# Delta-net inverse levels: the plain inverse as a TensorE transpose of the updated transposed inverse

## The chip, the cores and the metric

The kernel runs on one core of one Trainium2 chip. The metric is the device time of one execution in microseconds, here the median of three runs. A core has TensorE (PE, with its weight loads shown apart as PEld), VectorE (DVE), ScalarE (ACT), GpSimd (POOL) and SyncE (SP), each with a queue of its own that is worked off in order. They wait for each other by semaphores.

## What is computed

One inference step of a two-layer hybrid decoder: a recurrent layer (RG-LRU channels beside gated delta-net heads), an attention layer with top-k keys, an MLP behind each. The change lies in the gated delta net of the first layer: 4 heads of 128 x 128 state, 1024 prompt tokens, and 32 sample tokens. Per chunk and head the reference solves a unit lower triangular system:

```python
lmat = jnp.where(strict, jnp.einsum('bhnid,bhnjd->bhnij', kb, k) * decay, 0.0)
amat = lmat + jnp.eye(C, dtype=f32)
rhs = jnp.concatenate([v * beta[..., None], kb * jnp.exp(gc)[..., None]], axis=-1)
sol = lax.linalg.triangular_solve(amat, rhs, left_side=True, lower=True, unit_diagonal=True)
```

and then goes through the chunks one after the other with the state: `vnew = u_i - w_i S`, `o = qg_i S + a_i vnew`, `S = S gl_i + kd_i^T vnew`.

## The kernel before

The kernel takes the prompt in 8 chunks of 128 tokens (QB = 8) and all 32 sample tokens as a ninth block. It does not solve the system but makes the inverse of `amat` explicitly, in 4 heads at once, by doubling: the inverses of the diagonal blocks of size 2, 4, ... 128. It holds the inverse X twice, plain (`xi`) and transposed (`xti`), 128 x 4 x 128 f32 each. Block size 2 comes from masks (`first_xt`, `first_x` on VectorE). Six levels (LEVELS = 6, l = 0 to 5) follow for each chunk, each made of these steps:

- `level_y` (TensorE, line 1426): the product Y of the off-diagonal part `lo{l}` and `xti`, to PSUM bank 3. The `lo` parts are cut out of `lm` by GpSimd (line 1234).
- `y_copy` (ScalarE, line 1789): bank 3 to `yy` in SBUF.
- `level_x` (TensorE): line 1441, the product of `xi` and `yy` to bank 5, the update of the transposed inverse; then line 1445, for levels 0 to 4, the product of `yy` and `xi` to bank 4, the update of the plain inverse.
- `level_xt` (VectorE, line 2133): `xti` = `xti` minus bank 5. `level_xi` (VectorE, line 2142): `xi` = `xi` minus bank 4.

The next level's `level_y` needs `xti` only; the next `level_x` needs `yy` and `xi`. Each engine's order is written out by hand. TensorE's loop over the chunks c, with the steps of the next chunk (c + 1) and of the chunk before (c - 1) put between the levels:

```python
level_y(c, 0); key_state(c - 1); gates(c + 1); level_x(c, 0); level_y(c, 1); betas(c + 1); new_values(c - 1)
level_x(c, 1); level_y(c, 2); keys_t(c + 1); outputs(c - 1); level_x(c, 2); level_y(c, 3)
values_t(c + 1); key_key(c + 1); state_step(c - 1); level_x(c, 3); level_y(c, 4); lower(c + 1)
level_x(c, 4); level_y(c, 5); key_query(c + 1); level_x(c, 5)
```

VectorE's order in the same loop (lines 2167 to 2190): right side of c - 1; then `level_xt`, `level_xi` of level 0; `decay` (next chunk, line 2065); level 1's pair; `key_gate` (2076, 2078); level 2's pair; `decay_beta` and `query_gate`; level 3's pair; `lower_t` (2100) and `first_xt` (2115, 2116); level 4's pair; `state` of c - 1 (2155) and `first_x` (2122, 2123); `level_xt` of level 5; `attention` (2106). Four of these matter to TensorE's queue: `lower` (line 1415, four transposes) waits for `lower_t`; the first `level_x` of a chunk waits for `first_x` and for the last `level_xt` of the chunk before; `level_y(c + 1, 0)` waits for `first_xt` and the `lo` parts; `key_state` waits for `state`.

An fp32 product of one 128x128 tile by 128 columns appears in the trace as two matmul records with two weight loads, a transpose of it as one of each; a step for 4 heads is thus 8 or 4 records. In the text a chunk's "level l" runs from `level_y(c, l)` on; the update that precedes it is that of level l - 1.

Of the kernel before, what the change touches and what calls it, by code (L numbers as in the profile page):

```python
# [19 lines left out]
ALU = mybir.AluOpType  # L20
# [10 lines left out]
QB = SEQ // P  # L31
# [6 lines left out]
DN_H = 4  # L38
# [19 lines left out]
LEVELS = 6  # L58
# [127 lines left out]
def build(nc, A, O):  # L186

    ctx = ExitStack()
    with ctx:
# [3 lines left out]
        def at(name, shape, dt, off):  # L193
            return nc.alloc_sbuf_tensor_at(name, shape, dt, offset=base + off)
# [16 lines left out]
        ident = at("ident", [P, P], F32, S0 + ROW)  # L211
# [51 lines left out]
        dn = {}  # L263
        for k, n in enumerate(names):
            dn.setdefault(n, []).append(at(f"dn_{n}_{k}", [P, DN_H, P], F32, G0 + HB * k))
        dn = {n: tiles if len(tiles) > 1 else tiles[0] for n, tiles in dn.items()}
# [21 lines left out]
        def quad(bank):  # L288
            return ps[:, bank, :].rearrange("p (h n) -> p h n", h=4)
# [957 lines left out]
        def _(pe):  # L1247
# [13 lines left out]
            for k in range(2 * (QB + 1)):  # L1261
                t, half = k // 2, k % 2
                w = P if t < QB else SMP
# [57 lines left out]
            for m in range(RT):  # L1321
                for g in range(2):
                    if m > 0:
                        pe.wait_ge(S["ri_read"], 2 * (m - 1) + g + 1)
                    for t, (c0, n) in enumerate(CUTS512):
                        mm = pe.matmul(ps[:, 3 * g + t, 0:n], wax[:, g, m, :], xr[:, m, c0:c0 + n], start=True, stop=True)
# [31 lines left out]
            def span_of(c):  # L1358
                return (c * P, P) if c < QB else (SEQ, SMP)

            def gates(c):
                t0, w = span_of(c)
                if c:
                    pe.wait_ge(S["lm_r"], c)
                    pe.wait_ge(S["lt_r"], c)
                pe.transpose(ps[0:w, 2, 0:P], rows[:, t0:t0 + w], ident[:, :]).then_inc(S["pe_col"], 1)
                for h in range(DN_H):
                    mm = pe.matmul(quad(0)[:, h, 0:w], cst[:, C_SELG + h, :], rows[:, t0:t0 + w], start=True, stop=True)
                mm.then_inc(S["pe_bc"], 1)

            def betas(c):
                t0, w = span_of(c)
                if c:
                    pe.wait_ge(S["attn_r"], c)
                for h in range(DN_H):
                    mm = pe.matmul(quad(1)[:, h, 0:w], cst[:, C_SELB + h, :], rows[:, t0:t0 + w], start=True, stop=True)
                mm.then_inc(S["pe_bcb"], 1)

            def keys_t(c):
                t0, w = span_of(c)  # L1380
                pe.wait_ge(S["cols_r"], c + 1)
                for h in range(DN_H):
                    mm = pe.transpose(quad(2)[0:w, h, :], qkvz[:, 4 + h, t0:t0 + w], ident[:, :])
                mm.then_inc(S["pe_kt"], 1)

            def values_t(c):
                t0, w = span_of(c)
                pe.wait_ge(S["kd_r"], c + 1)
                for h in range(DN_H):
                    mm = pe.transpose(quad(2)[0:w, h, :], qkvz[:, 8 + h, t0:t0 + w], ident[:, :])  # L1390
                mm.then_inc(S["pe_vt"], 1)
# [10 lines left out]
            def key_query(c):  # L1402
                t0, w = span_of(c)
                pe.wait_ge(S["decb_r"], c + 1)
                for h in range(DN_H):
                    mm = pe.matmul(quad(1)[0:w, h, 0:w], qkvz[:, 4 + h, t0:t0 + w], qkvz[:, h, t0:t0 + w],
                                   start=True, stop=True)
                mm.then_inc(S["pe_qk"], 1)

            def lower(c):  # L1410
                _, w = span_of(c)
                pe.wait_ge(S["vb_r"], c + 1)
                pe.wait_ge(S["lt_r"], c + 1)
                for h in range(DN_H):
                    mm = pe.transpose(quad(2)[0:w, h, 0:w], dn["lt"][0:w, h, 0:w], ident[0:w, 0:w])
                mm.then_inc(S["pe_l"], 1)

            def level_y(c, l):
                _, w = span_of(c)
                pe.wait_ge(S["lo_r"], c * LEVELS + l + 1)  # L1420
                if l:
                    pe.wait_ge(S["x_sb"], c * LEVELS + l)
                else:
                    pe.wait_ge(S["xt0_r"], c + 1)
                for h in range(DN_H):
                    mm = pe.matmul(quad(3)[0:w, h, 0:w], dn[f"lo{l}"][c % 2][0:w, h, 0:w], dn["xti"][c % 2][0:w, h, 0:w],  # L1426
                                   start=True, stop=True)
                mm.then_inc(S["pe_y"], 1)

            def level_x(c, l):  # L1430
                _, w = span_of(c)
                pe.wait_ge(S["y_sb"], c * LEVELS + l + 1)
                if l:
                    pe.wait_ge(S["xi_sb"], c * (LEVELS - 1) + l)
                else:
                    pe.wait_ge(S["x0_r"], c + 1)
                    if c:
                        pe.wait_ge(S["x_sb"], c * LEVELS)
                xi = dn["xi"][c % 2]
                for h in range(DN_H):  # L1440
                    mm = pe.matmul(quad(5)[0:w, h, 0:w], xi[0:w, h, 0:w], dn["yy"][0:w, h, 0:w], start=True, stop=True)  # L1441
                mm.then_inc(S["pe_x"], 1)
                if l < LEVELS - 1 and c < QB:
                    for h in range(DN_H):
                        mm = pe.matmul(quad(4)[0:w, h, 0:w], dn["yy"][0:w, h, 0:w], xi[0:w, h, 0:w], start=True, stop=True)  # L1445
                    mm.then_inc(S["pe_xi"], 1)

            def key_state(c):
                pe.wait_ge(S["kbg_r"], c + 1)
                if c:  # L1450
                    pe.wait_ge(S["st_r"], c)
                    pe.wait_ge(S["o_st"], c)
                for h in range(DN_H):
                    mm = pe.matmul(quad(6)[:, h, :], dn["kbg"][c % 2][:, h, :], dn["st"][:, h, :], start=True, stop=True)
                mm.then_inc(S["pe_ks"], 1)

            def new_values(c):
                pe.wait_ge(S["rr_r"], c + 1)
                pe.wait_ge(S["x_sb"], (c + 1) * LEVELS)
                for h in range(DN_H):  # L1460
                    mm = pe.matmul(quad(7)[:, h, :], dn["xti"][c % 2][:, h, :], dn["rr"][:, h, :], start=True, stop=True)
                mm.then_inc(S["pe_vn"], 1)
# [10 lines left out]
            def state_step(c):  # L1473
                pe.wait_ge(S["kd_r"], c + 1)
                for h in range(DN_H):
                    mm = pe.matmul(quad(7)[:, h, :], dn["kd"][c % 3][:, h, :], dn["vn"][:, h, :], start=True, stop=True)
                mm.then_inc(S["pe_ds"], 1)
# [8 lines left out]
            for c in range(QB):  # L1486
                level_y(c, 0)
                if c:
                    key_state(c - 1)
                gates(c + 1)  # L1490
                level_x(c, 0)
                level_y(c, 1)
                betas(c + 1)
                if c:
                    new_values(c - 1)
                level_x(c, 1)
                level_y(c, 2)
                keys_t(c + 1)
                if c:
                    outputs(c - 1)  # L1500
                level_x(c, 2)
                level_y(c, 3)
                values_t(c + 1)
                key_key(c + 1)
                if c:
                    state_step(c - 1)
                level_x(c, 3)
                level_y(c, 4)
                lower(c + 1)
                level_x(c, 4)  # L1510
                level_y(c, 5)
                key_query(c + 1)
                level_x(c, 5)

# [9 lines left out]
            w = SMP  # L1524
# [15 lines left out]
            for h in range(DN_H):  # L1540
                mm = pe.transpose(quad(1)[0:w, h, :], ks_s[:, h, 0, :], ident[:, :])
# [3 lines left out]
            for h in range(DN_H):  # L1545
                mm = pe.matmul(quad(1)[0:w, h, :], dn["xti"][QB % 2][0:w, h, 0:w], dn["rr"][0:w, h, :], start=True, stop=True)
# [3 lines left out]
            for h in range(DN_H):  # L1550
                mm = pe.matmul(quad(2)[:, h, 0:w], dn["vn"][0:w, h, :], dn["attn"][QB % 2][0:w, h, 0:w], start=True, stop=True)
# [3 lines left out]
            for b in range(DEC_BATCH):  # L1555
# [3 lines left out]
                for h in range(DN_H):  # L1559
                    mm = pe.matmul(quad(4 + b % 4)[:, h, :], kdm[0:w, b, h, :], dn["vn"][0:w, h, :], start=True, stop=True)  # L1560
# [323 lines left out]
        def _(dve):  # L1884
# [9 lines left out]
            for k in range(1, 2 * (QB + 1), 2):  # L1894
                t = k // 2
                w = P if t < QB else SMP
# [85 lines left out]
            e, w, lw, d, z, o = tmp4  # L1982
# [152 lines left out]
            def level_xi(c, l):  # L2135
                xi = dn["xi"][c % 2][:, :, :]
                dve.wait_ge(S["pe_xi"], c * (LEVELS - 1) + l + 1)
                if l:
                    dve.wait_ge(S["xi_sb"], c * (LEVELS - 1) + l)
                else:  # L2140
                    dve.wait_ge(S["x0_r"], c + 1)
                dve.tensor_tensor(xi, xi, quad(4), ALU.subtract).then_inc(S["xi_sb"], 1)

            def right_side(c):
                dve.wait_ge(S["vb_r"], c + 1)
# [45 lines left out]
            w = SMP  # L2191
# [127 lines left out]
```

## Time and profile before

| | |
|---|---|
| runs | 3517.77, 3520.88, 3520.67 us; median 3520.67 |
| profiled execution | 3520.2 us, span from first to last instruction 3518.4 |
| TensorE busy | 3022.9 us (86%), weight loads 2746.5 (78%) |
| VectorE / ScalarE / GpSimd busy | 1344.2 (38%) / 742.6 (21%) / 922.1 (26%) |
| mean granted TensorE clock | 0.898 |
| chunk loop with the changed lines | about 490 to 701 us of the span |

Most of the span is the two MLPs, whose products (line 1301) the change does not touch. A busy share says how much an engine had to do, not which engine's work ended last at a given step; that is seen in the timeline, where a row gives the start, the length, the engine, the line, and in brackets how long the engine had been idle before and who released it. Matmul ends in the trace are modelled; the starts of the weight loads (PEld) show best when TensorE takes up a group. Rows whose engine was never idle carry no bracket.

### The profile page before, as it was taken

Reading aid. Unit: us, or ns where it says so; the run is one execution under the profiler, and the core shown is the slowest. Engines: PE = TensorE matmul, PEld = TensorE weight load, DVE = VectorE, ACT = ScalarE, POOL = GpSimd, SP = SyncE. Lnnn points to the kernel's source line nnn. Section 1 sums busy time; section 2 is a strip of 40 time slices with the busy share of each in tenths; the row PEclk is TensorE's granted clock in tenths of the full one; section 3 lists DMA queues with packets and bytes.
Section 4 is the critical chain, followed back from the end, with each engine's and each line's share of the span. In section 5 each row is a group of like instructions: output and inputs, shape, how many; then the busy total and the mean of one; then the engine's idle time right before and its main releaser. Section 6 shows DMA issues by size and latency. Waiting matters only on the chain.

```text
span 3518.4 us, 44240 instructions
## 1 busy us (share of the span) xinstructions
PE 3022.9 (86%) x17455; PEld 2746.5 (78%) x17464; DVE 1344.2 (38%) x1829; ACT 742.6 (21%) x1144; POOL 922.1 (26%) x561
## 2 busy tenths in 40 slices
PE   6999389969899999999998900689889999999996
PEld 5999169949899999999994300344579999999996
DVE  6641556643422222225111588753124322222225
ACT  3320523320200000002001465233211100000001
POOL 2433012213233434343330100000003333333331
PEclk8999679959999999999996755699769999999998
DMA  4110000011111111112211110000321111111111
GB/s 137 42 48 21 33 25 1 2 58 63 31 45 45 48 45 45 48 45 73 66 40 46 30 36 0 1 24 10 106 72 42 37 43 41 44 45 45 45 45 64
DMA packets 237206, 152.71 MB, mean 43 GB/s; under 512 B 21243, under 2 KB 232884, under 8 KB 236169
## 3 DMA queue, kind: packets, MB, share of 16 engines
q1 hardware_dynamic: 226000, 121.17, 12.1%
q10 hardware_dynamic: 11116, 30.33, 2.4%
q8 instruction: 57, 0.93, 0.1%
q14 instruction: 33, 0.27, 0.0%
HBM read 133.46 MB, written 18.01 MB: 43 GB/s over the span
## 4 chain that ended last, share of the span: by engine, by line
PE 71%; DVE 10%; ACT 4%; issue 2%; ACTq 0%; DVEq 0%; DMA 0%
PE ps L1301 52%; ACT junk L822 2%; PE ps L651 2%; PE ps L720 2%; PE ps L684 1%; PE ps L1441 1%; DVE sc L951 1%; PE ps L1426 1%; PE ps L1350 1%; PE ps L1445 1%; DVE hl L2273 1%; PE ps L753 1%; PE ps L622 1%; PE ps L608 1%; PE ps L1341 1%
## 5 line engine op out<-in xcount | busy, mean ns | idle before, releaser
L1196 POOL TENSOR_TENSOR w_hi<-w_raw,ones 128x512 fp32r<-128x512 f32 (+1 forms) x250 | 370.5, 1482 | 2226.6 <-PE ps L1301 1975.5
L1301 PE MATMUL ps<-xh,w_hi 128*128 128x352 f32 x2928 | 638.8, 326 | 59.1 <-DVE xl L2224 20.7
L1301 PE MATMUL ps<-xh,w_lo 128*128 128x352 f32 x2928 | 634.6, 324 | 0.0
L1301 PE MATMUL ps<-xl,w_hi 128*128 128x352 f32 x2928 | 634.6, 325 | 0.0
L1301 PEld LDWEIGHTS ps<-xh,w_hi 128*128 128x128 f32 x2928 | 502.7, 190 | 63.7 <-issue 59.9
L1301 PEld LDWEIGHTS ps<-xh,w_lo 128*128 128x128 f32 x2928 | 506.3, 189 | 0.0
L1301 PEld LDWEIGHTS ps<-xl,w_hi 128*128 128x128 f32 x2928 | 501.2, 189 | 0.0
L1199 POOL TENSOR_TENSOR w_lo<-w_raw,w_hi 128x512 fp32r<-128x512 f32 (+1 forms) x250 | 481.0, 1924 | 19.6
L2289 DVE TENSOR_TENSOR x<-x,ps 128x1056 f32<-128x1056 f32 x128 | 160.5, 1254 | 501.7 <-PE ps L1301 501.7
L1301 PE MATMUL ps<-hh,w_hi 128*128 128x352 f32 x1536 | 333.0, 325 | 13.7 <-DVE hl L2273 13.7
L1865 ACT ACTIVATE hs<-hu 128x1056 f32<-128x1056 f32 x64 | 69.7, 1089 | 1253.3 <-DVE hu L2265 1253.3
L1301 PE MATMUL ps<-hh,w_lo 128*128 128x352 f32 x1536 | 331.1, 323 | 0.0
L1301 PE MATMUL ps<-hl,w_hi 128*128 128x352 f32 x1536 | 330.4, 323 | 0.0
L2265 DVE SCALAR_TENSOR_TENSOR hu<-ps,rstd 128x1056 f32<-128x1056 f32 x64 | 80.5, 1258 | 560.6 <-PE ps L1301 560.1
L651 PE MATMUL ps<-oq 128*128 128x512 f32 (+3 forms) x192 | 92.8, 578 | 216.8 <-DVEq L335 180.1
L1301 PEld LDWEIGHTS ps<-hh,w_hi 128*128 128x128 f32 x1536 | 260.8, 189 | 17.9 <-ACT hh L1867 17.9
L1301 PEld LDWEIGHTS ps<-hh,w_lo 128*128 128x128 f32 x1536 | 263.3, 188 | 0.0
L1301 PEld LDWEIGHTS ps<-hl,w_hi 128*128 128x128 f32 x1536 | 261.0, 188 | 0.0
L651 PEld LDWEIGHTS ps<-oq 128*128 128x128 f32 x192 | 39.6, 227 | 253.7 <-DVEq L335 180.9
L1234 POOL TENSOR_TENSOR dn_lo<-dn_lm,cst 128x512 f32<-128x512 f32 (+1 forms) x49 | 67.4, 1409 | 206.2 <-ACT dn_lm L1784 206.2
L2273 DVE TENSOR_TENSOR hl<-hs,hh 128x1056 fp32r<-128x1056 f32 x64 | 115.1, 1809 | 7.2 <-DVE hu L2265 5.2
L977 DVE TENSOR_SCALAR_CACHE_REDUCE junk<-sc,trial 128x384 f32<-128x384 f32 (+4 forms) x130 | 98.7, 815 | 1.1
(364 smaller groups left out, 3025.2 us busy)
## 6 DMA issues: line engine op xcount, KB each, us to landing
w_raw<-in_w_up SPq DMA_DIRECT2D x64, 512.0 KB, 4.0
w_raw<-in_w_down SPq DMA_DIRECT2D x128, 256.0 KB, 2.7
w_raw<-in_w_in_rec SPq DMA_DIRECT2D x24, 512.0 KB, 3.9
x_spill<-x ACTq DMA_DIRECT2D x2, 4224.0 KB, 12.3
x<-x_spill ACTq DMA_DIRECT2D x4, 2112.0 KB, 7.7
w_raw<-in_w_in_att SPq DMA_DIRECT2D x16, 512.0 KB, 3.7
kpg<-in_cache_k SPq DMA_DIRECT2D x64, 128.0 KB, 2.0
vpg<-in_cache_v SPq DMA_DIRECT2D x64, 128.0 KB, 2.0
```

Source lines behind the costliest of these rows:

```text
L651: pe.matmul(ps[:, bank, 0:cn], oq[:, GRP * kv + g, i * P:(i + 1) * P], oq[:, 8 + kv, c0:c0 + cn], start=True, stop=False, skip_group_check ...
L720: pe.matmul(out, vpg[b % 4][:, p, kv * P:(kv + 1) * P], pt_s[:, p, 32 * q4:32 * q4 + 16], start=p == 0, stop=False)
L822: ins = act.activation(junk[0:pn, junk_off[q]:junk_off[q] + w], s, ACT.Sign, scale=-1.0, bias=trial[0:pn, q:q + 1].bitcast(F32), accum_out ...
L977: own.did(dve.tensor_scalar(junk[0:pn, junk_off[q]:junk_off[q] + w], s, lim, 0.0, op, ALU.add, accum_out=cnt[0:pn, q:q + 1]))
L1196: pool.tensor_tensor(w_hi[:, j % 2, 0:n], w_raw[:, j % 2, 0:n], ones[:, 0:1].to_broadcast([P, n]), ALU.mult).then_inc(w_hi_done, 1)
L1199: pool.tensor_tensor(w_lo[:, j % 2, 0:n], w_raw[:, j % 2, 0:n], w_hi[:, j % 2, 0:n].bitcast(F32), ALU.subtract).then_inc(w_split, 1)
L1234: pool.tensor_tensor(dn[f"lo{l}"][c % 2][0:w, :, 0:w], dn["lm"][0:w, :, 0:w], cst[0:w, C_LEVEL + l:C_LEVEL + l + 1, 0:w].to_broadcast([w, ...
L1301: mm = pe.matmul(ps[:, 3 * (j % 2) + t, 0:n], w[:, j % 2, k * P:(k + 1) * P], r[:, k, c0:c0 + n], start=(k == 0 and p == 0), stop=(k == kt ...
L1865: act.activation(hs[:, q % 2, :], hu[:, q % 2, :], ACT.Square).then_inc(S["hsq_r"], 1)
L2265: dve.scalar_tensor_tensor(hu[:, q % 2, :].rearrange("p (a t) -> p a t", a=3), set_view(first + q, 0, 3)[:, :, 0:352], 0.0, r3, ALU.max, A ...
L2273: dve.tensor_tensor(hl[:, q - 1, :], hs[:, (q - 1) % 2, :], hh[:, q - 1, :].bitcast(F32), ALU.subtract)\
L2289: dve.tensor_tensor(xm, xm, set_view(j, 0, 3)[:, :, 0:352], ALU.add).then_inc(set_free, 1)
```

## The change

The product `yy` x `xi` of line 1445 and its subtraction are gone. In their place a new TensorE step `level_t(c, l)`, for l = 1 to 5, stands right behind `level_y(c, l)`: it transposes the updated `xti` into bank 4, and VectorE copies the bank into `xi`. `level_xi` keeps its place in VectorE's order and waits for the same semaphore.

```diff
@@ TensorE @@
                 mm.then_inc(S["pe_x"], 1)
-                if l < LEVELS - 1 and c < QB:
-                    for h in range(DN_H):
-                        mm = pe.matmul(quad(4)[0:w, h, 0:w], dn["yy"][0:w, h, 0:w], xi[0:w, h, 0:w], start=True, stop=True)
-                    mm.then_inc(S["pe_xi"], 1)
+
+            def level_t(c, l):
+                pe.wait_ge(S["x_sb"], c * LEVELS + l)
+                if c * (LEVELS - 1) + l > 1:
+                    pe.wait_ge(S["xi_sb"], c * (LEVELS - 1) + l - 1)
+                for h in range(DN_H):
+                    mm = pe.transpose(quad(4)[:, h, :], dn["xti"][c % 2][:, h, :], ident[:, :])
+                mm.then_inc(S["pe_xi"], 1)
...
                 level_x(c, 0)
                 level_y(c, 1)
+                level_t(c, 1)
                 betas(c + 1)
...
                 level_x(c, 1)
                 level_y(c, 2)
+                level_t(c, 2)
                 keys_t(c + 1)
...
                 level_y(c, 3)
+                level_t(c, 3)
                 values_t(c + 1)
...
                 level_y(c, 4)
+                level_t(c, 4)
                 lower(c + 1)
                 level_x(c, 4)
                 level_y(c, 5)
+                level_t(c, 5)
                 key_query(c + 1)
                 level_x(c, 5)
@@ VectorE, level_xi @@
-                dve.tensor_tensor(xi, xi, quad(4), ALU.subtract).then_inc(S["xi_sb"], 1)
+                dve.tensor_copy(xi, quad(4)).then_inc(S["xi_sb"], 1)
```

## Rows read from the trace of the kernel before

**Rows 1.** Stretch busy times: length, five engines (PE, PEld, DVE, ACT, POOL), clock, DMA.

```profile
490.00:701.00 211.00, 205.88 (x1753) 197.34 (x1754) 142.85 (x240) 69.82 (x166) 67.06 (x49) 1.00 0.01 1
```

**Rows 2.** Timeline of chunk 4, levels 1 and 2: start, length, engine, line.

```profile
601.03 0.97 PEld L1441 LDWEIGHTS ps<-dn_yy,dn_xi 128*128 128x128 f32 x8
...
601.92 0.97 PEld L1445 LDWEIGHTS ps<-dn_xi,dn_yy 128*128 128x128 f32 x8
...
602.23 0.69 DVE L2133 TENSOR_TENSOR dn_xti<-dn_xti,ps 128x512 f32<-128x512 f32 x1 [2.07 <-PE ps L1441]
603.04 0.97 PEld L1426 LDWEIGHTS ps<-dn_xti,dn_lo 128*128 128x128 f32 x8
...
603.13 0.69 DVE L2142 TENSOR_TENSOR dn_xi<-dn_xi,ps 128x512 f32<-128x512 f32 x1 [0.20 <-PE ps L1445]
...
603.92 0.47 PEld L1383 LDWEIGHTS ps<-ident,qkvz 128*128 128x128 f32 x4
...
604.36 0.30 PEld L1469 LDWEIGHTS ps<-dn_qg,dn_st 128*128 128x128 f32 x2
```

**Rows 3.** Groups by line: busy us, mean ns, idle before.

```profile
L1445 PEld LDWEIGHTS ps<-dn_xi,dn_yy 128*128 128x128 f32 x320 | 38.9, 192 | 0.0
L2142 DVE TENSOR_TENSOR dn_xi<-dn_xi,ps 128x512 f32<-128x512 f32 x40 | 27.5, 688 | 8.2 <-PE ps L1445 8.2
...
L1072 DVE COPY ptt<-ps 128x512 f32<-128x512 f32 x16 | 11.1, 691 | 7.5 <-PE ps L678 7.3
```

**Rows 4.** Timeline of chunk 4, level 4, TensorE and VectorE.

```profile
612.47 0.69 DVE L2133 TENSOR_TENSOR dn_xti<-dn_xti,ps 128x512 f32<-128x512 f32 x1 [2.34 <-PE ps L1441]
...
613.97 0.68 DVE L2100 TENSOR_TENSOR dn_lt<-ps,dn_decb 128x512 f32<-128x512 f32 x1
...
614.77 0.42 PEld L1415 LDWEIGHTS ps<-ident,dn_lt 128*128 128x128 f32 x4 [0.52 <-issue]
...
615.15 0.97 PEld L1441 LDWEIGHTS ps<-dn_yy,dn_xi 128*128 128x128 f32 x8
...
615.48 0.69 DVE L2116 TENSOR_TENSOR dn_xti<-dn_xti,cst 128x512 f32<-128x512 f32 x1
...
616.36 0.69 DVE L2133 TENSOR_TENSOR dn_xti<-dn_xti,ps 128x512 f32<-128x512 f32 x1 [0.18 <-PE ps L1441]
```

**Rows 5.** Timeline from level 5 of chunk 3 to chunk 4's first X.

```profile
589.69 8.31 POOL L1234 TENSOR_TENSOR dn_lo<-dn_lm,cst 128x512 f32<-128x512 f32 x6 [18.12 <-ACT dn_lm L1784]
...
589.91 0.69 DVE L2133 TENSOR_TENSOR dn_xti<-dn_xti,ps 128x512 f32<-128x512 f32 x1 [0.18 <-PE ps L1441]
...
590.80 0.69 DVE L2142 TENSOR_TENSOR dn_xi<-dn_xi,ps 128x512 f32<-128x512 f32 x1 [0.21 <-PE ps L1445]
591.41 1.12 DVE L2155 SCALAR_TENSOR_TENSOR dn_st<-dn_st,g_last,ps 128x128 f32<-128x128 f32 x4
...
592.44 1.52 DVE L2122 TENSOR_TENSOR dn_xi<-dn_lm,cst 128x512 f32<-128x512 f32 x1
...
595.56 0.68 DVE L2133 TENSOR_TENSOR dn_xti<-dn_xti,ps 128x512 f32<-128x512 f32 x1
...
596.35 0.97 PEld L1441 LDWEIGHTS ps<-dn_yy,dn_xi 128*128 128x128 f32 x8
```

**Rows 6.** Timeline of chunk 0, level 2: update, then the next X.

```profile
498.71 0.69 DVE L2133 TENSOR_TENSOR dn_xti<-dn_xti,ps 128x512 f32<-128x512 f32 x1 [1.23 <-PE ps L1441]
...
501.36 0.97 PEld L1441 LDWEIGHTS ps<-dn_yy,dn_xi 128*128 128x128 f32 x8 [0.49 <-ACT dn_yy L1789]
```

**Rows 7.** Stretches with transposes alone, their clock; and a product at half clock.

```profile
20.00:30.00 10.00, 8.67 (x64) 8.39 (x62) 6.38 (x11) 4.96 (x9) 0.52 (x1) 1.00 0.06 24
...
3490.00:3500.00 10.00, 1.09 (x4) 0.72 (x4) 9.96 (x8) 0.60 (x1) 0.00 (x0) 0.50 0.00 0
3500.00:3510.00 10.00, 7.60 (x56) 7.60 (x57) 6.67 (x9) 3.58 (x6) 0.00 (x0) 0.72 0.45 180
...
482.06 1.83 PEld L1376 LDWEIGHTS ps<-rows,cst 128*128 128x128 f32 x8
```

## The prediction

> **What bounds the kernel now.** I read the page first (busy shares, then the 40 slices), then the busy times of the stage in which the changed lines run, then its timeline for one whole chunk, and last the durations by line. The changed lines run only in the delta-net chunk loop, in the stretch 490 to 701 us of the span. There TensorE is busy 205.9 of 211 us at a granted clock of 1.00, its weight loads 197.3, VectorE 142.9, ScalarE 69.8 [rows 1]. This looks purely TensorE-bound, and an edit that halves a TensorE product looks like a gain. What the busy share does not say is which wait ends last at each step, so I read one level in the timeline.
>
> I call E the moment at which VectorE has finished updating the transposed inverse (`level_xt`). In chunk 4, level 1 [rows 2]: the X product's weight loads start at 601.03 and need 0.89 (eight loads, the next group follows at 601.92); the product of the plain inverse (line 1445) starts at 601.92; VectorE's update runs 602.23 to 602.92 = E; the next Y product starts at 603.04, that is E + 0.12. Eight loads from 601.92 would have been through at 602.81. So Y waits 0.23 us **for VectorE, not for its place on TensorE**. TensorE's line 1445 sits exactly in the 1.12 us (601.92 to 603.04) in which TensorE has nothing else that it could do. It is cover, and its removal alone moves nothing. This is the main reading.
>
> **The change part by part.** The unit prices first. A four-head fp32 product is eight loads, 0.89 us of TensorE; a four-head transpose is four, 0.47 us from first load to the end of the last and 0.44 us to the next group (603.92 to the group behind it) [rows 2]. The weight loads of line 1445 number 320 at 192 ns: 40 groups of eight (8 chunks, 5 levels) [rows 3].
>
> (1) *Removed: 40 products of line 1445.* Each gives back 0.89 us of TensorE, 35.7 us in all, but every one of them lies between the X product and the next Y, which cannot start before E + 0.12. Gain on the path: 0.
>
> (2) *Added: 40 four-head transposes behind the Y product.* They read what Y reads, so they wait for nothing new, but all that TensorE does afterwards is in order behind them: 0.44 us each where TensorE's order sets the next X, 40 x 0.44 = 17.7 us if this is so everywhere.
>
> (3) *The subtraction becomes a copy.* The subtraction takes 688 ns; a VectorE copy of 128x512 f32 out of PSUM takes 691 ns elsewhere in this trace [rows 3]. No gain. Bounds of this price: 0.69, and 1.64 if beside GpSimd it behaved like `first_x`, whose two operations start at 592.44 and give way at 595.56 while GpSimd runs [rows 5] (1.56 each). That one reads only SBUF; the update of the inverse from PSUM at 590.80 ran beside the same GpSimd work in 0.69, which is the nearer row, so I take 0.69.
>
> (4) *The moved wait.* `level_xi` keeps its place in VectorE's queue, right behind `level_xt`. Before, what it waits for was ready 0.21 us after E (603.13 against 602.92) [rows 2]. Now it is ready only after Y and the transposes: 0.12 + 0.89 + 0.47 + 0.27 = E + 1.75 (the 0.27 is what passes between the last load of a transpose group and its reader, from 0.2 to 0.3 in these rows). So the copy runs E + 1.75 to E + 2.44 and everything queued behind it on VectorE starts at E + 2.36 instead of E + 0.81 (603.13 plus the 0.61 pitch of successive operations, as 590.80 to 591.41 shows [rows 5]): 1.55 us later. Who suffers is to be seen level by level.
>
> *Levels 1 to 3.* Between Y and X lie other products: two of 0.89 at level 1, 2.2 and 2.7 us at levels 2 and 3. The next X is due at the earliest at 0.12 + 0.89 + 0.44 + 1.78 = E + 3.2; the copy is ready at 2.44. Queued behind it are the 1.1 to 1.4 us for the next chunk's gates and decays, done by E + 3.8, and the next update is due at 3.2 + 1.20 = 4.4. Hidden. Cost 0.44 per level, 1.3 us per chunk.
>
> *Level 4.* Behind `level_xi` stands `lower_t` of the next chunk, and TensorE's `lower` waits for that, with X queued behind it. Before: E = 613.16, `lower_t` 613.97, `lower` 614.77, X at 615.15 = E + 1.99, the next update starts 1.21 later [rows 4]. After: `lower_t` E + 2.36 to 3.05, `lower` at 3.17, X at 3.55. That is +1.56 us, and it contains the 0.44 of the transposes. `first_xt` ends 2.20 after `lower_t` starts (613.97 to 616.17), so at 4.56, before the update is due at 4.76: no more on top.
>
> *Level 5 to the next chunk's first X.* Before, VectorE runs without a gap: inverse 590.80, state 591.41, `first_x` 592.44, last update 595.56 to 596.24, and X of the next chunk starts at 596.35 [rows 5], 0.12 behind it. This chain is as long as TensorE's own order there. It now starts 1.55 later, so X starts 1.55 later; TensorE's own order (X5 at E + 2.56, then 0.89 + 0.89 + 0.89 + 1.0) would be ready at E + 6.2 against VectorE's 7.3. +1.55 us. `first_x` stays beside GpSimd's 8.31 us of work (589.69 on) [rows 5], since that moves later with `lower` as well.
>
> Sum per chunk: 3 x 0.44 + 1.56 + 1.55 = **4.43 us** on a chunk of 26.45 (two ends of level 4's update, 590.60 and 617.05 [rows 4, 5]). Chunk 0 has no products of a chunk before: there X waited for ScalarE at E + 1.96 (499.40 to 501.36 [rows 6]) and will wait for the copy at E + 2.56, +0.60 twice; +0.44; +1.56; and without the state step the last one is 6.25 against 5.63, +0.6: 3.8 in all. Chunk 7 prepares the 32-wide sample block, whose steps are short, so its last two levels cost between 0.6 (the copy alone) and 1.55 each; I take 1.0 and 0.6, 2.9 in all. Total 6 x 4.43 + 3.8 + 2.9 = 33.3 us. No later stage touches this. The profiled execution took 3520.2 us (span 3518.4), the median of the runs is 3520.67, 0.5 above. 3520.67 + 33.3 = **3554**.
>
> A rule of the skill speaks for the change: the Trainium skill, Perfetto Trace Analysis, section Transposes, asks that logical transposes use the transpose mode. By the rows a transpose is indeed half a product [rows 2]. By that rule alone the sum would be 40 x 0.45 saved, which is the first rival below.
>
> **The rivals.** *TensorE's order is the bound (faster).* If Y did not have to wait for the update, each level would be 0.89 - 0.44 = 0.45 shorter: 40 x 0.45 = 17.8 us, 3503. For it: 97% busy TensorE [rows 1]. Against: E + 0.12 in the timeline. It decides where the work left behind X lasts longer than VectorE's 0.31 + 0.69 + 0.12; after the edit none is left there.
>
> *VectorE's detour is free.* If `lower_t` and the state step had slack of 1.1 us that I overlook, only the transposes' 0.44 stays at each level: 3520.7 + 17.7 = 3538. For it: VectorE idles 32% of the stage [rows 1]. Against: it idles before `level_xt`, not in the two chains named.
>
> *The copy slows beside GpSimd.* It hits only the copies in the last level, 0.95 x 7 = 6.7 more: 3561.
>
> *The transpose is emitted as a full product* (the change does not do what it says): 40 x 0.45 more, 3572. Against: `lower`'s transposes of the same kind of tile take four loads [rows 4].
>
> *The clock falls.* TensorE's issue share drops from some 94% to (26.45 - 5 x 0.45) / 30.9 = 78%, with gaps of 1.1 us. At the 1.2 GHz level a product's eight loads take 1.83 instead of 0.97 us [rows 7]. If the whole loop ran so, its 24.2 us of TensorE work a chunk would become 48: 8 x (48 - 26) = 180 us more, 3700. Against: stretches with transposes alone were granted 1.00 (20 to 30 us, issue 84%), and one rose from 0.50 to 0.72 on nothing but transposes (3490 to 3510) [rows 7]. The Trainium skill, TensorE: Matmul & The Clock Gate, Part 4: PE-mode transpose, says that transposes do not count as busy for the clock; [rows 7] speak against that here. By it the price of this rival stays the same and only its chance grows.
>
> **How the numbers follow.** The forecast, 3545 to 3562, gets 0.74; the free detour 0.10; the slow copy 0.05; the full-price transpose 0.02; the gain 0.05; the clock 0.04. Predicted is the forecast's 3554. The range goes from the free detour, less 2 for its own scatter, to the slow copy plus 5: 3536 to 3566. It leaves out the gain, the full-price transpose and the clock, 0.11, and some tails. About 0.2%, 7 us, is what a measurement of this kernel can tell from no change. All cases but the gain are slower by more than that; of the gain's 0.05 I give 0.04 to faster and 0.01, with 0.01 of the free detour, to the middle: faster 0.04, same 0.02, slower 0.94.
>
> **What would show it.** In the changed kernel's timeline: Y still starts E + 0.12, now after a gap of 1.1 us on TensorE; the transposes are four loads in 0.44; `level_xi` starts about E + 1.75 and lasts 0.69; `lower` starts near E + 3.2 at level 4; the first X of a chunk about 7.3 after level 4's E; a steady chunk 30.9 us; the clock in the loop 1.00. Wrong would be: Y earlier than E + 0.12, `lower` at its old E + 1.6, a chunk below 28.7 (free detour) or a clock under 1.00.

## The result and the profile after

The changed kernel takes 3552.35 us (median of 4 runs, 3549.14 to 3553.39) against 3520.78 before (4 runs): 31.6 us more, ratio 1.009, interval 1.0072 to 1.0107. The forecast was 3554, 33.3 more. The profiled execution took 3553.4, its span is 3551.6.

The page's row of busy times after the change, and TensorE's busy tenths in 40 slices of the span, first before and then after. TensorE has become less busy and the kernel slower:

```profile
PE 3009.4 (85%) x17304; PEld 2730.9 (77%) x17304; DVE 1332.7 (38%) x1829; ACT 743.5 (21%) x1144; POOL 916.6 (26%) x561
...
PE   6999389969899999999998900689889999999996
...
PE   5999377777999999999998910589879999999996
```

TensorE's busy time falls by 13.5 us against the 3022.9 of before, the span grows by 33.2. In the slices of the loop (sixth to eighth) the digits are now 7, 7, 7 where they were 8, 9, 9; the end of the longer loop reaches into the ninth. The stretch of the loop, in the columns of [rows 1]:

```profile
490.00:733.00 243.00, 190.65 (x1576) 179.13 (x1577) 140.80 (x238) 71.01 (x168) 67.23 (x49) 0.99 0.01 3
```

Of the loop's 211 us before, TensorE was idle in 5; of these 243 it is idle in 52. Of the waits of this stretch, those of VectorE and TensorE that are longest in total name the places (engine and line, who it waited for, us in total, times, longest):

```profile
DVE dn_xi L2151 <- PE ps L1449: 71.0, 40, 2.8
PEld ps L1426 <- issue: 39.2, 38, 1.0
PE ps L1426 <- DVE dn_xti L2142: 34.9, 40, 0.9
DVE dn_xti L2142 <- PE ps L1441: 28.9, 33, 1.9
...
PE ps L1415 <- DVE dn_lt L2109: 12.8, 9, 1.5
```

The first row is VectorE standing still 40 times in front of the copy: 71.0 us, where it waited 8.2 in front of the subtraction [rows 3]. The third is TensorE in front of Y, 40 times 0.87; the second is the same gap seen from the weight loads ("issue" means that the profile names nothing that they waited for). The gap was there before, filled by the product. The last is `lower`, 12.8 us in total and 1.5 at the longest, where it was 2.6 and 0.4 in the kernel before.

Level 4 of chunk 4 in the timeline, to be laid beside [rows 4]:

```profile
632.01 0.69 DVE L2142 TENSOR_TENSOR dn_xti<-dn_xti,ps 128x512 f32<-128x512 f32 x1 [1.23 <-PE ps L1441]
632.82 0.97 PEld L1426 LDWEIGHTS ps<-dn_xti,dn_lo 128*128 128x128 f32 x8 [1.03 <-issue]
...
633.70 0.47 PEld L1449 LDWEIGHTS ps<-ident,dn_xti 128*128 128x128 f32 x4
...
634.45 0.69 DVE L2151 COPY dn_xi<-ps 128x512 f32<-128x512 f32 x1 [1.75 <-PE ps L1449]
635.06 0.68 DVE L2109 TENSOR_TENSOR dn_lt<-ps,dn_decb 128x512 f32<-128x512 f32 x1
...
635.85 0.42 PEld L1415 LDWEIGHTS ps<-ident,dn_lt 128*128 128x128 f32 x4 [1.68 <-issue]
...
636.24 0.97 PEld L1441 LDWEIGHTS ps<-dn_yy,dn_xi 128*128 128x128 f32 x8
```

E is 632.70. Y starts at E + 0.12 after 1.03 us without a weight load; the transposes are four loads; the copy starts at E + 1.75; `lower` at E + 3.15 and X at E + 3.54, where it was E + 1.99. Then level 5 and the next chunk's first X, beside [rows 5]:

```profile
637.44 0.69 DVE L2142 TENSOR_TENSOR dn_xti<-dn_xti,ps 128x512 f32<-128x512 f32 x1 [0.18 <-PE ps L1441]
...
639.88 0.69 DVE L2151 COPY dn_xi<-ps 128x512 f32<-128x512 f32 x1 [1.75 <-PE ps L1449]
640.49 1.11 DVE L2164 SCALAR_TENSOR_TENSOR dn_st<-dn_st,g_last,ps 128x128 f32<-128x128 f32 x4
...
641.52 1.20 DVE L2131 TENSOR_TENSOR dn_xi<-dn_lm,cst 128x512 f32<-128x512 f32 x1
...
644.32 0.68 DVE L2142 TENSOR_TENSOR dn_xti<-dn_xti,ps 128x512 f32<-128x512 f32 x1
...
645.11 0.97 PEld L1441 LDWEIGHTS ps<-dn_yy,dn_xi 128*128 128x128 f32 x8 [0.66 <-issue]
```

The first X comes 6.98 us after E (638.13), where it was 5.75. TensorE stood 0.66 us in front of it, so it is VectorE's chain that sets it.

### The profile page after: what moved, and what is told of

It reads as the page before. It is cut to its first block, busy times and chain, and to the rows that moved or that the text cites. A ratio compares the mean times of both kernels' runs of the same rounds, so it can differ in the third digit from the quotient of the medians.

```text
span 3551.6 us, 43968 instructions
## 1 busy us (share of the span) xinstructions
PE 3009.4 (85%) x17304; PEld 2730.9 (77%) x17304; DVE 1332.7 (38%) x1829; ACT 743.5 (21%) x1144; POOL 916.6 (26%) x561
## 3 DMA queue, kind: packets, MB, share of 16 engines
q1 hardware_dynamic: 226000, 121.17, 11.9%
## 4 chain that ended last, share of the span: by engine, by line
PE 70%; DVE 11%; ACT 4%; issue 2%; DVEq 0%; ACTq 0%; DMA 0%
PE ps L1301 52%; ACT junk L822 2%; PE ps L651 2%; PE ps L720 2%; PE ps L1426 1%; PE ps L684 1%; PE ps L1441 1%; DVE sc L951 1%; PE ps L1350 1%; DVE hl L2282 1%; DVE dn_xti L2142 1%; PE ps L622 1%; PE ps L753 1%; PE ps L608 1%; PE ps L1341 1%
```

## The experiments

Besides the median of the runs I give the time of the chunk loop, from the first to the last `y_copy` on ScalarE in the profiled execution. It is 206.9 us before (492.6 to 699.5) and 239.3 in the changed kernel (494.8 to 734.1), +32.4. The rest of the kernel scatters by several us from run to run, so the loop tells small effects better than the median. It is read from one execution of each kernel; the two of e5's kernel have 199.2 and 199.3.

| kernel | median us (runs) | ratio to before, interval | loop us | loop against before |
|---|---|---|---|---|
| changed kernel | 3552.35 (4) | 1.009, 1.0072 to 1.0107 | 239.3 | +32.4 |
| e1_no_product | 3515.78 (10) | 0.999, 0.9981 to 1.0 | 205.9 | -1.0 |
| e2_transposes_added | 3529.16 (8) | 1.0027, 1.0016 to 1.0038 | 218.9 | +12.0 |
| e3_vector_order | 3550.67 (4) | 1.0078, 1.006 to 1.0096 | 237.9 | +31.0 |
| e4_levels_1_to_3 | 3530.23 (7) | 1.0033, 1.0021 to 1.0044 | 217.8 | +10.9 |
| e6_detour_hidden | 3539.92 (3) | 1.0062, 1.0044 to 1.008 | 228.2 | +21.3 |
| e7_gaps_order_alone | 3509.94 (7) | 0.9972, 0.9961 to 0.9984 | 202.8 | -4.1 |
| e5_gaps_filled | 3505.64 (5) | 0.9963, 0.9949 to 0.9977 | 199.2 | -7.7 |
| e5b_gaps_filled, the same kernel | 3504.48 (5) | 0.9958, 0.9944 to 0.9972 | 199.3 | -7.6 |

The runs of the kernel before beside them had medians of 3518.95 (e1 to e4), 3519.85 (e5) and 3519.66 (e5b, e6, e7). Of e6's four runs one took 5827.63 us, for a reason that no trace here shows, and is left out.

### e1: the product taken out, nothing put in

```diff
-                if l < LEVELS - 1 and c < QB:
-                    for h in range(DN_H):
-                        mm = pe.matmul(quad(4)[0:w, h, 0:w], dn["yy"][0:w, h, 0:w], xi[0:w, h, 0:w], start=True, stop=True)
-                    mm.then_inc(S["pe_xi"], 1)
...
-                dve.wait_ge(S["pe_xi"], c * (LEVELS - 1) + l + 1)
...
-                dve.tensor_tensor(xi, xi, quad(4), ALU.subtract).then_inc(S["xi_sb"], 1)
+                dve.scalar_tensor_tensor(xi, quad(5), 0.0, xi, ALU.mult, ALU.add).then_inc(S["xi_sb"], 1)
```

> The kernel before with the 40 four-head products of line 1445 taken out and nothing put in; VectorE does an operation of the same size (plain inverse plus zero times bank 5) right behind level_xt, so the plain inverse stays at its first value and the output is not the reference's. Cover theory (Y waits for VectorE's update, the product only filled that time): no change to 1 us faster, about 3520, each Y still starts 0.12 us after the update, behind a TensorE gap of about 1.1 us. Rival (TensorE's order is the bound): 40 x 0.89 = 35.7 us faster, 3485.

Measured: the loop is 1.0 us shorter, not 35.7. The median is 3.2 us lower, at the edge of what can be told; 2 of these do not lie in the loop. Level 1 of chunk 4:

```profile
601.10 0.97 PEld L1441 LDWEIGHTS ps<-dn_yy,dn_xi 128*128 128x128 f32 x8
...
602.30 0.69 DVE L2129 TENSOR_TENSOR dn_xti<-dn_xti,ps 128x512 f32<-128x512 f32 x1 [2.36 <-PE ps L1441]
...
603.10 0.97 PEld L1426 LDWEIGHTS ps<-dn_xti,dn_lo 128*128 128x128 f32 x8 [1.03 <-issue]
```

From X's first load to Y's first load it is 2.00 us; with the product between them it was 2.01 (601.03 to 603.04 [rows 2]). It is 2.00 or 2.01 in front of each of these 40 Y in both kernels. Eight loads more or less in this place change nothing. The reading on which the forecast rests is shown, and the rival of TensorE's order falls.

### e2: the transposes added to the kernel before

```diff
+            def level_t(c, l):
+                pe.wait_ge(S["xi_sb"], c * (LEVELS - 1) + l)
+                for h in range(DN_H):
+                    pe.transpose(quad(4)[:, h, :], dn["xti"][c % 2][:, h, :], ident[:, :])
...
                 level_y(c, 1)
+                level_t(c, 1)
```

and so behind the Y of levels 2 to 5.

> The kernel before with the change's 40 four-head transposes added behind Y, into bank 4 that the product then overwrites; nobody reads them. It measures the transposes' place in TensorE's order without VectorE's detour. Theory: 0.44 us at levels 1 to 3, nothing at level 4 (0.5 us of slack in front of lower), about 0.3 us at level 5, some 12 us in all, 3533. Rival (the whole loss is TensorE time of the transposes): 3552, as much as the change itself. Second rival (transposes vanish in slack): 3521.

Measured: loop +12.0, median +10.2. The transposes alone are worth a good third of the loss in the loop. At level 4 they cost nothing, as expected: Y starts at 620.98 and X at 622.86, 1.88 us apart, as before (613.28 is E + 0.12 by [rows 4], X at 615.15, 1.87 apart):

```profile
620.98 0.97 PEld L1426 LDWEIGHTS ps<-dn_xti,dn_lo 128*128 128x128 f32 x8
...
621.87 0.47 PEld L1451 LDWEIGHTS ps<-ident,dn_xti 128*128 128x128 f32 x4
...
622.48 0.42 PEld L1415 LDWEIGHTS ps<-ident,dn_lt 128*128 128x128 f32 x4
...
622.86 0.97 PEld L1441 LDWEIGHTS ps<-dn_yy,dn_xi 128*128 128x128 f32 x8
```

So the other 20 us of the changed kernel's loop are not the transposes' time on TensorE. They come only when the reader of the plain inverse waits behind them; the rows of levels 4 and 5 above show where.

### e4: the change at levels 1 to 3 only

```diff
+def by_transpose(c, l):
+    return l < 3
```

with the product and the subtraction where this is false, the transposes and the copy where it is true.

> The changed kernel with the transposes only for levels 1 to 3; levels 4 and 5 get the plain inverse by the product and subtraction as in the kernel before. Theory: only 3 x 0.44 a chunk remain (0.6 twice and 0.44 in chunk 0), 11 us over before, 3532; the other 20 us of the loss belong to levels 4 and 5. Rival (the loss is spread evenly over the 40 transposes): 24/40 of 31.6 = 19 us, 3540.

Measured: loop +10.9, median +11.3. Levels 4 and 5 take as long as in the kernel before, to 0.01 us each. The remaining 21.5 us of the changed kernel's loop belong to the 16 pairs of levels 4 and 5 and to what they set off. The even spread falls.

### e3: two steps of VectorE moved ahead of the copy

```diff
-                level_xi(c, 3)
                 lower_t(c + 1)
+                level_xi(c, 3)
                 first_xt(c + 1)
                 level_xt(c, 4)
-                level_xi(c, 4)
                 if c:
                     state(c - 1)
+                level_xi(c, 4)
```

> The changed kernel with two steps of VectorE moved ahead of the copy it waits for: lower_t of the next chunk ahead of level 3's level_xi, the state step ahead of level 4's. Detour theory: X at level 4 starts at E + 2.56 instead of 3.55 (0.99 less), the next chunk's first X at E + 6.2 instead of 7.0 (0.7 less); some 12 us in all, 3540. Rival (the queue order on VectorE is free, the loss is elsewhere): 3552.

Measured: 3550.67, the loop only 1.4 us shorter than in the changed kernel. The expectation of the time failed, although the starts that it named came true: in chunk 4 E is 630.34 and X starts at 632.89, E + 2.55, and the next chunk's first X starts at E + 6.23 where the clock did not fall (605.99 to 612.22, chunk 3 to 4). What it had left out lies between level 4's X and the update behind it:

```profile
632.69 0.68 DVE L2124 TENSOR_TENSOR dn_xti<-dn_lt,cst 128x512 f32<-128x512 f32 x1
632.89 0.97 PEld L1441 LDWEIGHTS ps<-dn_yy,dn_xi 128*128 128x128 f32 x8 [0.65 <-ACT dn_yy L1798]
...
633.19 8.34 POOL L1234 TENSOR_TENSOR dn_lo<-dn_lm,cst 128x512 f32<-128x512 f32 x6 [20.86 <-ACT dn_lm L1793]
633.41 1.64 DVE L2125 TENSOR_TENSOR dn_xti<-dn_xti,cst 128x512 f32<-128x512 f32 x1
634.97 0.68 DVE L2142 TENSOR_TENSOR dn_xti<-dn_xti,ps 128x512 f32<-128x512 f32 x1
...
635.76 1.41 PEld L1426 LDWEIGHTS ps<-dn_xti,dn_lo 128*128 128x128 f32 x8 [1.90 <-issue]
...
637.04 0.87 PEld L1449 LDWEIGHTS ps<-ident,dn_xti 128*128 128x128 f32 x4
```

Two things. An earlier `lower` starts GpSimd's work earlier, and the second operation of `first_xt`, which takes 0.69 when GpSimd is idle [rows 4], now runs beside it and takes 1.64. That puts the update back to E + 4.63, where it was E + 4.74 (637.44 against 632.70), and most of the gain of level 4 is gone. And the gap on TensorE grows from 1.03 to 1.90 us, after which the granted clock falls to the lower level: eight loads take 1.41 instead of 0.97, four 0.87 instead of 0.47. Chunks 0 to 6 have one such gap each. Four of the seven were followed by a fall (chunks 2, 4, 5 and 6: eight loads in 1.41 to 1.78), three were not (0, 1 and 3: 0.97). Five of the loop's stretches show both kinds:

```profile
520.00:550.00 30.00, 24.33 (x207) 23.18 (x206) 19.05 (x31) 9.07 (x22) 9.13 (x8) 1.00 0.00 1
550.00:580.00 30.00, 24.33 (x195) 23.30 (x194) 17.72 (x31) 9.00 (x21) 9.14 (x7) 0.94 0.00 1
580.00:610.00 30.00, 24.33 (x207) 23.17 (x206) 18.94 (x31) 9.03 (x21) 7.34 (x6) 1.00 0.00 1
610.00:640.00 30.00, 24.34 (x194) 23.32 (x193) 18.12 (x30) 9.03 (x21) 9.14 (x8) 0.94 0.00 1
640.00:670.00 30.00, 24.34 (x195) 23.32 (x195) 17.57 (x30) 9.04 (x21) 7.26 (x6) 0.95 0.00 1
```

e3's four runs are 3552.65, 3551.83, 3549.51 and 3539.50, with a mean granted clock over the whole span of 0.896, 0.897, 0.897 and 0.901. The timeline is that of the first. Its four falls cost 5.5 us (a chunk, from first X to first X, takes 31.0 to 31.1 us with a fall and 29.66 without), so even without any of them it would not reach the fastest run, 13 us below it. What made that one fast stays open, since it has no timeline.

### e6: the same without the meeting with GpSimd

```diff
-                level_xi(c, 3)
                 lower_t(c + 1)
                 first_xt(c + 1)
+                level_xi(c, 3)
```

and the state step ahead of level 4's copy, as in e3.

> The changed kernel with VectorE's queue reordered as in e3_vector_order, but with first_xt too ahead of level 3's copy, so that GpSimd's work starts only after it. Contention theory of e3: there, first_xt's second operation met GpSimd (1.64 instead of 0.69 us), the gap on TensorE grew to 1.9 us, and the granted clock fell in half of the chunks. Here: X at level 4 at E + 3.1, gap 1.1, first_xt 0.69, clock 1.00, and level 5 as in e3: about 1.2 us a chunk less than the changed kernel, 3543. Rival (order on VectorE does not matter for the loss): 3551, and the clock falls as in e3.

Measured: 3539.92, the loop 11.1 us shorter than in the changed kernel. In chunk 4 (E is 623.84) the operations named above:

```profile
625.27 0.69 DVE L2125 TENSOR_TENSOR dn_xti<-dn_xti,cst 128x512 f32<-128x512 f32 x1
...
625.88 0.68 DVE L2151 COPY dn_xi<-ps 128x512 f32<-128x512 f32 x1
626.71 1.13 PE L1441 MATMUL ps<-dn_yy,dn_xi 128*128 128x128 f32 x8 [0.72 <-DVE dn_xi L2151]
627.88 0.69 DVE L2142 TENSOR_TENSOR dn_xti<-dn_xti,ps 128x512 f32<-128x512 f32 x1 [1.31 <-PE ps L1441]
```

and the stretch of the loop:

```profile
490.00:722.00 232.00, 190.37 (x1604) 179.75 (x1605) 140.35 (x242) 70.40 (x166) 65.44 (x48) 1.00 0.00 1
```

`first_xt`'s operation takes 0.69 again, X starts at E + 2.84 (626.68; 3.1 was expected), the update at E + 4.04, the clock of the loop is 1.00. A chunk takes 29.08 us, 1.44 less than in the changed kernel's 30.52. So a third of the loss in the loop was VectorE's order, not the transposes. Of the 21.3 us that are left, 10.9 are levels 1 to 3 (e4); the rest lies at levels 4 and 5, where X waits for the copy, which still comes later than the subtraction did.

This kernel and e3 differ in one place of one queue. It removes the meeting and the longer gap together, but the chunks of e3 tell the two apart: those without a fall take 29.66 us, 0.58 more than here, which is the meeting, some 4 us over the loop; the four with a fall take 1.3 to 1.4 more again, 5.5 us, which is the clock. Together they are the 9.7 us between the two loops.

### e5, e5b and e7: the gap filled

The gap between X and Y is worth something only if other work goes into it. e5 makes the plain inverse by transposes at levels 1 to 3 of chunks 1 to 7 (elsewhere by the product) and moves products of the neighbour chunks. TensorE's order, against the changed kernel:

```diff
                 level_x(c, 0)
+                if c:
+                    new_values(c - 1)
                 level_y(c, 1)
                 level_t(c, 1)
                 betas(c + 1)
+                level_x(c, 1)
                 if c:
-                    new_values(c - 1)
-                level_x(c, 1)
+                    outputs(c - 1, 0, 2)
                 level_y(c, 2)
                 level_t(c, 2)
                 keys_t(c + 1)
                 if c:
-                    outputs(c - 1)
+                    outputs(c - 1, 2, 4)
                 level_x(c, 2)
+                if c:
+                    key_key(c + 1)
                 level_y(c, 3)
                 level_t(c, 3)
                 values_t(c + 1)
-                key_key(c + 1)
                 if c:
                     state_step(c - 1)
+                else:
+                    key_key(c + 1)
```

The calls of `level_t` at levels 4 and 5 are gone. On ScalarE `value_copy(c - 1)` moves from behind to ahead of `y_copy(c, 1)`, on VectorE `right_side` from the start of a chunk to the end of the one before.

> The transposes only for levels 1 to 3 of chunks 1 to 7, everything else by the product, and work of the neighbour chunks moved into the gap that the missing product leaves on TensorE between X and Y: new_values behind the first X, half of outputs behind the second, key_key behind the third; ScalarE's value copy one place and VectorE's right side one place earlier so that they are ready. Cover theory: the gap of 1.1 us is now used, X is bound by the copy (E + 2.56) or by TensorE (E + 2.78), 0.23 + 0.45 + 0.45 less than the kernel before in each of 7 chunks, 8 us faster than before, 3513. Rival (the transpose way is worse wherever it stands): 3529 or more, as with transposes at levels 1 to 3 alone.

> The kernel of e5_gaps_filled again, beside e7 on the same chip. Theory: 8 us less than before in the chunk loop; the 14 us of e5 held 6 more from stretches behind the loop whose clock differs from run to run, so between 3505 and 3512. Rival (the 6 us are chance of that call): 3512.

> The order of e5_gaps_filled with the product and subtraction at every level, no transposes. It tells what of e5's gain is the new order of the neighbour chunks' work. Theory: the order removes only the 0.23 us for which Y waited, 0.2 a level in 3 levels of 7 chunks, 4 us: 3515, slower than e5; the rest of e5's gain is the cheaper transpose used in a filled gap. Rival (e5's gain is the order alone): the same time as e5.

Measured: 3505.64 and 3504.48 for e5's kernel, 15.2 us less than before in the second call (0.9958, 0.9944 to 0.9972): it beats both kernels, and the rival that transposes are worse wherever they stand falls. e7, the same order with the product at every level, has 3509.94; its seven runs (3507.78 to 3510.81) all lie above e5's five beside it (3503.74 to 3506.28), so the rival that e5's gain is the order alone falls too. In the loop e5 gains 7.6, e7 4.1, as worked out ahead (8 and 4); the medians came out lower than expected, 3504.48 just under the range of 3505 to 3512 and 3509.94 for 3515. So both parts are real: the order alone takes the 0.23 us for which Y waited, and the transpose adds 3.5 us once the time that it sets free is used. One level of e5b:

```profile
602.25 0.97 PEld L1445 LDWEIGHTS ps<-dn_yy,dn_xi 128*128 128x128 f32 x8
...
603.15 0.97 PEld L1403 LDWEIGHTS ps<-qkvz 128*128 128x128 f32 x8
...
603.46 0.69 DVE L2156 TENSOR_TENSOR dn_xti<-dn_xti,ps 128x512 f32<-128x512 f32 x1 [0.21 <-PE ps L1445]
604.26 0.97 PEld L1430 LDWEIGHTS ps<-dn_xti,dn_lo 128*128 128x128 f32 x8
```

`key_key` (L1403 here) stands in the gap, and Y still starts 2.01 us after X. In e7, where product and `key_key` both stand there, it is 2.68: TensorE's order has become the bound.

The medians moved by some 6 to 8 us more than the loop, in both kernels and both calls, so this is no chance of one call, as I had offered as a rival. From the last `y_copy` to the first product with `kdm` (a step of the sample tokens) it is 26.3 us before (699.5 to 725.8) and 21.7 in e5b (692.1 to 713.8). In this stretch TensorE works through 64 matmul records of 8 columns (`kq_s`), and the granted clock falls:

```profile
700.00:710.00 10.00, 10.00 (x67) 9.84 (x65) 4.10 (x11) 0.60 (x1) 0.00 (x0) 0.66 0.01 2
710.00:720.00 10.00, 10.00 (x48) 9.81 (x49) 0.25 (x1) 0.98 (x2) 0.00 (x0) 0.50 0.00 0
```

is the kernel before, and e5b

```profile
700.00:710.00 10.00, 9.72 (x57) 9.40 (x57) 0.68 (x3) 0.98 (x2) 0.00 (x0) 0.66 0.01 2
710.00:720.00 10.00, 8.24 (x45) 7.95 (x46) 4.24 (x15) 0.59 (x1) 0.00 (x0) 0.68 0.09 26
```

Counted from the last `y_copy` of each, the first 10 us were granted 0.68 before and 0.72 in e5b, the next 10 us 0.50 and 0.76. So 4.6 us of e5's gain are this stretch; some 3 more lie elsewhere behind or ahead of the loop and stay open. e1 has the same 21.7 us there with a gain of only 1.0 in the loop, and the changed kernel 24.5, so it is not the inverse's way that decides it. Why the clock comes back earlier in some of these kernels stays open.

## Why the prediction was right, point by point

- *Y waits for VectorE, the removed product was cover, gain 0.* Right. Y starts at E + 0.12 in the changed kernel, and e1 takes out 40 products for 1.0 us.
- *The transposes cost 0.44 where TensorE's order sets the next X; levels 1 to 3 are 0.44 each.* Right: e2 and e4 measured 12.0 and 10.9 us in the loop, worked out ahead as 12 and 11. One reading was off without effect: between Y and X of level 3 lie 2.2 us of other products, as at level 2, and not 2.7.
- *The copy costs what the subtraction did, beside GpSimd too.* Right: 692 ns is the median of the 40, and it was 0.69 at 639.88, beside GpSimd's work.
- *Level 4, +1.56.* Right: X at E + 3.54, forecast 3.55.
- *Level 5 to the next X, +1.55.* The mechanism is right, the size is too large: 6.98 against 7.30, so +1.23. The term that was mis-sized is `first_x` beside GpSimd: its first operation took 1.20 us, where I had kept 1.52 [rows 5]. Over the traces this operation took between 1.00 and 1.75 beside GpSimd, the second one 1.64 almost every time; what decides the length of the first is not shown.
- *The sum.* I had 3.8 for chunk 0, 26.6 for the six in the middle, 2.9 for the last. From one chunk's first X to the next chunk's, where the terms of the forecast end, it is 3.8 (23.33 to 27.09), 24.5 (158.70 to 183.15) and 4.1 (24.83 to 28.89), 32.3 in all. By levels, 10.7 of it are levels 1 to 3, 11.9 level 4, and 9.7 level 5 to the next first X. A steady chunk takes 30.52 us (update of level 0 at 615.79 to 646.31), forecast 30.9.
- *The clock stays at 1.00.* Right but for one place, and it is most of the reason why the last chunk is dearer. There Y and the transposes behind a gap ran at the lower level:

```profile
728.91 1.45 PEld L1426 LDWEIGHTS ps<-dn_xti,dn_lo 128*128 128x128 f32 x8 [1.03 <-issue]
...
731.55 0.69 DVE L2151 COPY dn_xi<-ps 128x512 f32<-128x512 f32 x1 [2.75 <-PE ps L1449]
```

The copy waits 2.75 instead of 1.75, 1.0 us more. The clock rival had 0.04 and the price of a whole loop at half clock. What exists is a smaller form of it, a fall of a few us behind a gap. In the changed kernel it cost about 1 us, in e3 four of them cost 5.5. The two errors of the sum, -2.1 in the middle and +1.2 at the end, cancel in part. That is luck: the total is off by 1.0 us, its parts by more.

The Trainium skill, TensorE: Matmul & The Clock Gate, Part 4: PE-mode transpose, says that transposes do not count as busy for the clock. The stretches with transposes alone speak against it: clock 1.00 from 20 to 30 us, and 0.50 rising to 0.72 at the end of the kernel [rows 7]. The experiments do not decide it: in e2 the clock of the loop is 1.00, but its transposes are groups of 0.44 us between products, and the gaps of 1.03 us without any TensorE work in e1 left the clock at 1.00 too.

The other rule weighed, that a logical transpose should use transpose (the Trainium skill, Perfetto Trace Analysis, section Transposes), holds here for the price of the operation, half a product. It became a gain only in e5, where that half had somewhere to go.

## What to carry to other kernels

Before halving an operation on the busiest engine, look at what starts the operation behind it: if that waits for another engine's result, the removed work was free, and what is added behind the wait costs in full wherever the engine's own order sets the next product (levels 1 to 3 here; at level 4 of e2 it cost nothing). A step that is moved from one side of a dependent product to the other also moves the wait of its reader; every step queued behind that reader starts later, and it costs where another engine waits for such a step (levels 4 and 5 here, not 1 to 3). So place the reader behind the steps that are ready, and look at what their earlier end sets off (e3 against e6). The gain of the cheaper operation has to be collected by filling the gap that it leaves with work that is ready: with transposes at levels 1 to 3 the loop was 10.9 us longer than before without such work and 7.6 shorter with it, 3.5 of which are the transpose's.

## What the runs showed of the hardware that I had not expected

A VectorE operation with SBUF operands alone took 1.64 us beside GpSimd's `lo` operations and 0.69 without them (e3 and e6, the same line), while one that reads PSUM kept its length beside them (0.68, e3 at 634.97). Hastening one engine's work (`lower`) thus cost VectorE 0.95 us in another step. And a gap of 1.90 us on TensorE, between stretches of full work, was followed by the lower clock level in four of seven cases in e3, at 1.3 to 1.4 us a case. In the changed kernel no gap of 1.68 us in front of `lower` was followed by slower loads, and of the gaps of 1.03 us in front of Y only the one in the last chunk. What sets that one apart is not shown.
